# Seven of 22 up-projection slabs in the second stack's feed-forward, as seven block products

## The edit

In both layers of the second stack, slabs 4, 6, 8, 10, 12, 14 and 16 of the 22 go through seven block products, in banks 4 and 5; the other 15 stay as they were, with the tiles in another order in the slab. `pairs` becomes `conv_pairs`; `block_products` holds M1 to M7. TensorE waits ahead of M6 for `conv_sums`, which VectorE raises when all four weight sums of that slab are done. From the second block slab on it also waits until the block slab before it has left its two banks.

In VectorE, the four weight sums of slab q (`sums_ahead`) stand at the end of slab q-2's work, the gated product of a slab behind the evacuation of the next, and the token sums of the whole input in slab 1. A block slab's evacuation is `add_products`, one subtraction, and the product with `std`, which reads SBUF.

```
+CONV_QUICK = (4, 6, 8, 10, 12, 14, 16)
...
             def conv_pairs(layer, rhs, event, after):
...
                     if s >= 3:
                         pe.wait_ge(bank_free, cnt.value("bank_free", s - 2))
...
+                    if s in CONV_QUICK:
+                        if CONV_QUICK.index(s):
+                            pe.wait_ge(bank_free, cnt.value("bank_free", CONV_QUICK[CONV_QUICK.index(s) - 1] + 1))
+                        nth = len(CONV_QUICK) * layer + CONV_QUICK.index(s) + 1
+                        mm = block_products(slot, up_sums[:, nth % 2], 4, rhs, lambda: pe.wait_ge(conv_sums, nth))
+                    else:
...
+            def block_products(slot, new, bank, rhs, sums_ready):
+
+                for name, (bk, c) in up_banks.items():
+                    if name == "M6":
+                        sums_ready()
+                    for m in range(4):
...
             def conv_ffn(layer):
                 root_of_mean(KD * P)
+                def sums_ahead(q):
...
+                    dve.wait_ge(landed[i % RING], landing(i))
+                    TT(new[:, 0], w[:, 2], w[:, 3], ALU.add)
+                    TT(new[:, 1], w[:, 0], w[:, 2], ALU.subtract)
+                    D()
+                    TT(new[:, 2], new[:, 0], w[:, 0], ALU.subtract)
+                    D()
+                    TT(new[:, 3], w[:, 1], new[:, 2], ALU.subtract).then_inc(conv_sums, 1)
...
+                def gated(s):
+
+                    dve.wait_ge(functions_for_dve, cnt.next("functions_for_dve"))
+                    STT(out=hidden[:, s], in0=gate4[:, 1], scalar=par("cb", 22 + s), in1=gate4[:, 0], op0=ALU.add,
+                        op1=ALU.mult)
+                    before_down(s, first + NF)
+
                 for s in range(NF):
                     dve.wait_ge(slab_used, cnt.next("slab_used"))
+                    if s in CONV_QUICK:
+                        pb = psum[:, 5].rearrange("p (a t) -> p a t", a=4)
+                        add_products(8, psum[:, 4], pb[:, 0:2], pb[:, 1:3], lambda: None)
+                        TT(quads[:, 10], quads[:, 2], psum[:, 4, 3 * P:], ALU.subtract).then_inc(bank_free, 1)
+                        D()
+                        TT(cbuf[:, :, 3:3 + T], quads[:, 8:12].rearrange("p (a u) t -> p a (u t)", a=2), both(std[:]),
+                           ALU.mult)
+                    else:
+                        TT(cbuf[:, :, 3:3 + T], psum[:, s % 4].rearrange("p (a t) -> p a t", a=2), both(std[:]),
+                           ALU.mult).then_inc(bank_free, 1)
+                    D()
+
+                    if s > 0:
+                        gated(s - 1)
+                        D()
                     conv_taps([gate4[:, 0], gate4[:, 1]], cbuf,
+                              [lambda a, j=j: par("cw", 44 * j + 22 * a + s) for j in range(3)]).then_inc(inputs_for_act, 1)
+                    if s == CONV_QUICK[0] - 3:
+                        token_sums(h2, up_tokens, 0, 4)
+                    if s + 2 in CONV_QUICK:
+                        sums_ahead(s + 2)
+                    D()
+                gated(NF - 1)
...
-        w.append(pair_slabs(up[:, :DFF], up[:, DFF:]))
+        w.append(quarter_pair_slabs(up[:, :DFF], up[:, DFF:]))
```

More of the change, by code:

```diff
@@ L330, in build @@
         second_sums = sem("second_sums")
+        conv_sums = sem("conv_sums")
         freed = {}
@@ L556, in first_slab, with conv_pairs @@
                 at[0] += 1
-            def pairs(rhs, event, after=None, first=None):
-                if first is not None:
-                    first_slab(first, lambda n, k: n * KD + k)
+            def block_products(slot, new, bank, rhs, sums_ready):
[3 more added lines that the diff above has]
+                    for m in range(4):
+                        x1, x2, t = rhs(2 * m), rhs(2 * m + 1), up_tokens[:, m]
+                        w, v = dict(M1=(tile_at(slot, m), x1[:, 0:P]),
+                                    M2=(tile_at(slot, 4 + m), x2[:, 0:P]),
+                                    M3=(new[:, 3, m], x2[:, P:T]),
+                                    M4=(tile_at(slot, 12 + m), t[:, 3]),
+                                    M5=(new[:, 0, m], t[:, 0]),
+                                    M6=(new[:, 2, m], t[:, 1]),
+                                    M7=(new[:, 1, m], t[:, 2]))[name]
+                        mm = pe.matmul(psum[:, bank + bk, c * P:(c + 1) * P], lhsT=w, rhs=v,
+                                       start=m == 0 and name in ("M1", "M5"), stop=m == 3, skip_group_check=True)
+                return mm
+            def conv_pairs(layer, rhs, event, after):
                 cnt.seen[event] += KD
-                begin = 0 if first is None else 1
-                for s in range(begin, NF):
+                for s in range(NF):
                     slot = at[0] % RING
@@ L568, in pairs @@
                         pe.wait_ge(bank_free, cnt.value("bank_free", s - 2))
-                    elif s == begin:
+                    elif s == 0:
                         fresh()
[L571 to L577, removed]
+                    if s in CONV_QUICK:
[4 more added lines that the diff above has]
+                    else:
+                        for n in range(2):
+                            for k in range(KD):
+                                if s == 0 and n == 0:
+                                    pe.wait_ge(sems[event], cnt.value(event, k + 1 - KD))
+                                mm = pe.matmul(psum[:, s % 4, n * T:(n + 1) * T],
+                                               lhsT=tile_at(slot, 8 * n + 4 * (k % 2) + k // 2), rhs=rhs(k),
+                                               start=k == 0, stop=k == KD - 1)
                     mm.then_inc(slab_used, 1)
                     at[0] += 1
-                    if s == 0 and after:
+                    if s == 0:
                         after()
@@ L1091, in cross @@
                 linear(8, KD, lambda k: h[:, k], hold=KD - 2)
-                pairs(lambda k: h2[:, k], "operands_of_dve", after=norm)
+                conv_pairs(layer, lambda k: h2[:, k], "operands_of_dve", norm)
                 down()
@@ L2329, in conv_ffn @@
                 root_of_mean(KD * P)
+                first = DEPTH * SLABS_1 + (layer + 1) * (SLABS_2 // 2) - 33
+                def sums_ahead(q):
+                    i = first + q
+                    w = ring[:, i % RING].rearrange("p (a t) -> p a t", a=4)
+                    nth = len(CONV_QUICK) * layer + CONV_QUICK.index(q) + 1
+                    new = up_sums[:, nth % 2].rearrange("p a u t -> p a (u t)")
+                    dve.wait_ge(landed[i % RING], landing(i))
[5 more added lines that the diff above has]
+                    TT(new[:, 3], w[:, 1], new[:, 2], ALU.subtract).then_inc(conv_sums, 1)
@@ L2330, in conv_ffn, with par @@
+                def par(name, off):
+                    a = C2[name][0] + off
+                    return p2[:, layer, a:a + 1]
+                def gated(s):
[3 more added lines that the diff above has]
+                    before_down(s, first + NF)
                 for s in range(NF):
                     dve.wait_ge(slab_used, cnt.next("slab_used"))
-                    TT(cbuf[:, :, 3:3 + T], psum[:, s % 4].rearrange("p (a t) -> p a t", a=2), both(std[:]),
-                       ALU.mult).then_inc(bank_free, 1)
@@ L2334, in conv_ffn @@
-                    D()
-                    def par(name, off):
-                        a = C2[name][0] + off + s
-                        return p2[:, layer, a:a + 1]
+                    if s in CONV_QUICK:
[8 more added lines that the diff above has]
+                           ALU.mult).then_inc(bank_free, 1)
@@ L2340, in conv_ffn @@
+                    D()
+                    if s > 0:
+                        gated(s - 1)
+                        D()
                     conv_taps([gate4[:, 0], gate4[:, 1]], cbuf,
-                              [lambda a, j=j: par("cw", 44 * j + 22 * a) for j in range(3)]).then_inc(inputs_for_act, 1)
-                    D()
-                    dve.wait_ge(functions_for_dve, cnt.next("functions_for_dve"))
-                    STT(out=hidden[:, s], in0=gate4[:, 1], scalar=par("cb", 22), in1=gate4[:, 0], op0=ALU.add,
-                        op1=ALU.mult)
```

1 line of the change is left out of this document (removed).

## The computation

```
def conv_ffn(xn, w_up, conv_w, conv_b, w_down):
    h = causal_depthwise_conv(xn @ w_up, conv_w) + conv_b      # 3 taps
    g, u = jnp.split(h, 2, axis=-1)                             # 2816 columns each
    return (jax.nn.gelu(g) * u) @ w_down
x = x + conv_ffn(rms_norm_2(x, ffn_norm[layer]), ffn_w_up[layer], ffn_conv_w[layer], ffn_conv_b[layer], ffn_w_down[layer])
```

## The kernel as it stood

| | us |
|---|---|
| median of 3 runs | 2716.16 |
| lowest and highest | 2715.24 and 2717.82 |
| the profiled execution, its own time | 2715.53 |
| its span in the trace | 2713.7 |

### Profiler output for the unedited kernel

The page is one execution under the profiler, slowest core; times in us unless marked ns, Lnnn a source line. Parts: engine busy times, 40 slices in busy tenths (PEclk is TensorE's granted clock), DMA queues, the critical chain, the costliest instruction groups (busy, mean ns, idle before and its releaser), DMA issues.

```text
span 2713.7 us, 39750 instructions
## 1 busy us (share of the span) xinstructions
PE 2674.1 (99%) x16396; PEld 2426.2 (89%) x16396; DVE 1577.0 (58%) x3274; ACT 495.6 (18%) x869; POOL 160.3 (6%) x138
## 2 busy tenths in 40 slices
PE   9999999999999999999999999999999999999998
PEld 8899899788999999889878999988888998888898
DVE  4687665655677778665564666535345662323565
ACT  2011343421000100343331100013210011211000
POOL 0000000000330330000000241000000000000000
PEclk9999999999999999999999999999999999999999
DMA  9887321526446556532344444442334444343442
GB/s 379 311 330 259 148 94 63 201 102 233 158 170 235 201 209 232 201 137 71 109 153 161 173 166 166 162 161 109 124 125 154 155 168 166 119 145 111 153 155 94
DMA packets 74437, 458.74 MB, mean 169 GB/s; under 512 B 8308, under 2 KB 9216, under 8 KB 28176
## 3 DMA queue, kind: packets, MB, share of 16 engines
q1 hardware_dynamic: 73120, 449.34, 45.6%
q0 software_dynamic: 1136, 6.86, 0.7%
HBM read 455.08 MB, written 1.09 MB: 168 GB/s over the span
## 4 chain that ended last, share of the span: by engine, by line
PE 91%; DVE 4%; DMA 2%; DVEq 1%; ACT 1%; issue 1%; ACTq 0%
PE psum L529 19%; PE psum L726 14%; PE psum L668 14%; PE psum L575 11%; PE psum L892 8%; PE psum L774 4%; PE psum L963 3%; PE psum L681 2%; PE psum L912 2%; PE psum L597 2%; PE psum L839 2%; DMA aring<-astream 2%; PE psum L610 1%; PE psum L786 1%; PE psum L865 1%; PE psum L983 1%
## 5 line engine op out<-in xcount | busy, mean ns | idle before, releaser
L529 PE MATMUL psum<-h,ring 128*128 128x256 f32 x1568 | 341.7, 379 | 1.4 <-DVE arena L1762 0.8
L529 PEld LDWEIGHTS psum<-h,ring 128*128 128x128 f32 x1568 | 297.4, 190 | 43.2 <-DVE arena L1762 1.1
L575 PE MATMUL psum<-aring,ring 128*128 128x256 f32 x1408 | 304.7, 379 | 1.7 <-issue 1.7
L575 PEld LDWEIGHTS psum<-aring,ring 128*128 128x128 f32 x1408 | 267.4, 190 | 38.7 <-issue 2.4
L726 PE MATMUL psum<-arena 128*128 128x128 f32 x2112 | 249.7, 275 | 1.2 <-DVE arena L1662 1.2
L726 PEld LDWEIGHTS psum<-arena 128*128 128x128 f32 x2112 | 242.6, 192 | 1.4 <-DVE arena L1662 1.4
L892 PE MATMUL psum<-h,ring 128*128 128x256 f32 x1024 | 237.0, 385 | 0.0
L892 PEld LDWEIGHTS psum<-h,ring 128*128 128x128 f32 x1024 | 193.5, 193 | 26.6 <-issue 1.9
L726 PE MATMUL psum<-arena,ring 128*128 128x128 f32 x1584 | 191.6, 275 | 0.0
L726 PEld LDWEIGHTS psum<-arena,ring 128*128 128x128 f32 x1584 | 184.3, 192 | 0.2
L668 PE MATMUL psum<-arena 128*128 128x128 f32 x1440 | 170.6, 275 | 0.0
(11 more groups left out here) (431 smaller groups left out, 3689.9 us busy)
## 6 DMA issues: line engine op xcount, KB each, us to landing
ring<-wstream SPq DMA_DIRECT2D x349, 1024.0 KB, 4.8
aring<-astream SPq DMA_DIRECT2D x128, 512.0 KB, 4.9
arena<-astream SPq DMA_DIRECT2D x16, 512.0 KB, 18.3
arena<-wstream SPq DMA_DIRECT2D x3, 1024.0 KB, 20.6
arena<-decays POOLq DMA_DIRECT2D x2, 1024.0 KB, 5.1
sq<-decays POOLq DMA_DIRECT2D x2, 1024.0 KB, 4.9
kst<-const SPq DMA_DIRECT2D x1, 1280.5 KB, 8.8
x<-xT SPq DMA_DIRECT2D x1, 1024.0 KB, 4.9
```

The costliest lines, as they stand in the source:

```text
L529: mm = pe.matmul(out, lhsT=tile_at(at[0] % RING, t), rhs=rhs(k), start=k == 0, stop=k == kt - 1)
L575: mm = pe.matmul(psum[:, s % 4, n * T:(n + 1) * T], lhsT=tile_at(slot, n * KD + k), rhs=rhs(k), start=k == 0, stop=k == KD - 1)
```

## A guess before measuring

TensorE's matmuls, filling 99% of the span, were taken as the bound. Profiled 2715.53 us + 7.6 (16.8 of stalls against 9.15 gained) + 3.5 for clock falls = 2726.6; 2727.3 for the median, given as 2727, range 2715 to 2735.

## Timing with the edit

Run time stayed within half a per cent, up by 0.47%.

The changed kernel took 2729.86 us (median) against 2715.86 us of the kernel before in runs beside it: ratio 1.0047, 95% interval 1.0036 to 1.0058, 14.0 us slower. A second comparison gave 2727.39 against 2717.27, ratio 1.0041 (1.0028 to 1.0054). The rows of "after" come from the second, since the first profiled execution ran at a granted clock of 0.555 from end to end (4664 us). The profiled execution used here took 2726.82 us, against 2715.53 us of the one before.

A forecast was written before the change was run, and what follows sets the result against it.

The forecast's parts named there:

- TensorE's gain, 9.15 us: Up stages of both layers: 14 block slabs, each 0.654 us shorter on TensorE than a plain slab's 6.907 us.
- The waits: TensorE ahead of M6: 12 idle times for late weight sums, 0.48 us or, at slabs 6, 10, 14, 2.32; 16.8 us.
- The cover: Up stage: VectorE has 8.69 us from TensorE's end of slab q-2 to raising the semaphore for block slab q.
- The rival of shorter chains: VectorE's work before each semaphore is 0.4 us shorter than summed, 4.8 us in all: 2719.0, no change; chance 0.14.
- The clock: Behind the six long stalls of the up stages: two falls taken, at 1.76 us each, 3.5 us; bounds 0 and 10.6.
- Neither rival: After long up-stage stalls: no clock fall, 2723.8 us, chance 0.22; or every one lowers it, 2734.4, chance 0.12 (all or nearly all).
- The number two: Clock falls taken for the six long up-stage stalls, since 2.32 us lies nearer the 2.55 that fell than the 1.81 that held.
- VectorE becomes the bound over slabs 4 to 16, whatever the semaphores: Up stage: over four slabs VectorE has about 27.4 us of work against TensorE's 26.3, so order is not the cause.
- nearly without idle time between slabs 4 and 16: Sign that the forecast is right: VectorE in the up stage hardly idles over these slabs.
- What was costed at nothing: Slab 4's sums, whole-input token sums, banks, weight stream and the stage's end into the down slabs: 0 us, no TensorE waits.
- The product with `std` from SBUF: VectorE in block slabs: taken as 0.69 us, 0.79 start to start; the skill's rule would make it 0.065 us shorter.
- the chance of 0.78: Whole kernel slower, over 2721.6 us: one to four clock falls 0.44, no fall 0.22, all or nearly all 0.12.

## Afterwards

### Why the prediction was right, and where it wasn't

Forecast 2727 us; the two medians are 2729.86 and 2727.39. Sign, place and mechanism held. By its own steps:

- **TensorE's gain, 9.15 us: right.** It was not seen bare in the changed kernel, but the run with the sums in front gave 8.91 and the one with GpSimd's 9.03 once the waits were gone, and 24 slabs without sums gave 15.68.
- **The waits: right in number and pattern, 1.2 us too long.** Twelve waits for the last weight sum, long at slabs 6, 10 and 14: 14.8 us in brackets, 15.6 us of time lost, instead of 16.8. Five of the six long ones are 2.08 or 2.09 instead of 2.32, five of the six short ones 0.24 to 0.26 instead of 0.48. The 0.24 has two parts. The chain from 2033.62 to 2044.47 took 10.85 us, not 11.01: 0.06 less to the first copy, 0.05 less in the weight sums, the rest in smaller pieces. This is the true error, 0.16 us in each of 12 chains, less the two waits in which VectorE stood still for no cause that shows. The other 0.08 is the bracket, which begins late. The cover itself was sized right: at slab 6 the loads of M6 would have started at 2040.42 + 1.89 = 2042.31, 8.69 us after 2033.62, as forecast, though by a shorter plain slab (6.80) and a longer M1 and M2 (1.89) than the rows of before gave. The rival of shorter chains asked for 0.4 us; the chains lost 0.16.
- **The clock: right in kind, low in count.** Three falls of 1.63 us (4.9) instead of two of 1.76 (3.5). Neither rival held in this execution: the clock didn't stay up, and not every long wait brought it down. The number two was a guess between bounds, by the nearness of lengths, and no run bears out that length alone decides (below). The Trainium skill, "TensorE: Matmul & The Clock Gate", section "HAM oscillation", where every recurring wait lowers the clock, agrees in kind alone: three of six did.
- **"VectorE becomes the bound over slabs 4 to 16, whatever the semaphores": wrong.** This step failed. VectorE does have more to do there than TensorE, and with the sums in front its lag grew from 0.31 to 3.76 us. But the chain has a stated end only where a semaphore is raised, and with the sums first the lag could grow over the whole stretch before it held up M6, and then by 0.15 us at the last block slab of one layer. In the changed kernel itself VectorE even had time to spare: in the first layer it waited for TensorE at the end of every block slab from 6 to 14, 5.9 us in all, so the sign "nearly without idle time between slabs 4 and 16" didn't come. The excess was there (1.1 us in four slabs forecast; 3.45 us of lag in ten, 1.4 in four); that it must become TensorE's time was not so over a stretch of this length; a longer one was not tried with this order. The forecast didn't need this step, since the sum of the waits went by the chains.
- **What was costed at nothing: right.** Slab 4 doesn't wait, no bank is late, and the first weight sum of the down projection after the stage stood at 2165.61, 9.52 us behind the last slab (10.2 forecast), without a wait of TensorE.
- **The product with `std` from SBUF** took 0.69 us, as long as from PSUM. The gap of 0.065 us, an estimate from the Trainium skill, "VectorE: DVE Perf Modes", section "The TRN2 errata", isn't there.

The parts cancelled in the total: 1.2 us too much for waits, against 1.4 us too little for the clock. That +11.1 came so near to +11.39 is luck in part. The range held, and the chance of 0.78 stood on the right side.

Left open: why the clock fell behind waits of 2.09 us and held behind three of 2.08, and why it held behind one of 2.98 us in the run with twelve slabs. No run tells those apart.

### What to carry to other kernels

Where an engine that isn't the bound makes an operand for the one that is, sum its work from the event that starts it to the semaphore, and put what the other engine waits for first: the same operations cost 11.4 us in one order and gained 8.9 us in another. That holds while the lag stays under the cover; here it had grown to it at the last block slab. Keep what waits remain short: here, once none exceeded 1.8 us, 4.9 us of clock were saved on top of 4.0 us of waits. Before giving spare work to an idle engine, look at whether its neighbour's operations become longer beside it.

### What the runs showed of the hardware

**GpSimd beside VectorE.** With GpSimd adding 128x512 fp32 tiles in SBUF, VectorE's operations that read two SBUF inputs took 1.6 to 3.5 times as long: the product with `std` 0.69 to 1.09, the gated product 0.48 to 1.34, the last four steps of the taps 1.84 to 4.62, a token sum 0.43 to 1.33 and 1.52. The first steps of the taps, with one input, went from 0.61 to 1.46. Operations with an input in PSUM kept their 0.42 and 0.28. The Trainium skill, "GPSIMD Engine Reference", section "1. Specifications", says that the two engines share SBUF interfaces and collide where VectorE has two SBUF inputs or runs in a mode that uses two ports; the trace agrees on the first, and no row shows in which mode the operations with one input ran. The run with seven slabs on GpSimd shows the same lengths (1.08 and 1.33 us for the product with `std` and the gated one) and gains all the same, because VectorE has the time there.

**The clock and the length of a wait.** In the changed kernel six waits of 2.08 to 2.46 us between dense stretches lowered it three times: it held behind three of 2.08 us and fell behind 2.09, 2.09 and 2.46. Waits up to 1.76 us in one run (twelve) and 1.56 us in another (six) never lowered it. With twelve slabs and the sums on GpSimd it fell in or behind five of six waits and held behind one of 2.98 us (1.00 from 2637 to 2645). In the kernel before it fell behind a wait of only 1.12 us that 32 matmuls of a single column followed (0.84 in the half us from 556.5, then 0.50). So the length of a wait alone doesn't settle it. In the changed kernel the fall came as TensorE resumed, and cost 1.63 us each time.
